# Sample attention: the context products of a step placed ahead of its rotary scores

**Profiler page.** How to read it: one execution, slowest core, us unless ns; L and a number is a source line. 1 busy time by engine, 2 the same in 40 slices (tenths; PEclk the granted TensorE clock), 3 DMA queues, 4 the chain that set the end, 5 groups by cost and what they waited for, 6 DMA issues and landing times. The chain is left out here.

```text
span 2436.2 us, 35363 instructions
## 1 busy us (share of the span) xinstructions
PE 2205.3 (91%) x12338; PEld 1947.5 (80%) x12338; DVE 1324.6 (54%) x2307; ACT 865.6 (36%) x1650; POOL 174.5 (7%) x201
## 2 busy tenths in 40 slices
PE   4799999999984698799779998988999999999998
PEld 2688888888874487788679998767999999999997
DVE  3477887887872366655444222325445444444544
ACT  2245554555552354566441111213112122111211
POOL 0001111011000000343200000000000000000000
PEclk8799999999995799899979999897999999999999
DMA  2231222222200310000031111311111111001102
GB/s 99 76 91 49 60 60 61 60 60 58 62 11 19 110 45 8 14 5 1 16 115 44 44 35 35 122 43 35 36 49 55 34 34 69 34 34 45 58 34 78
DMA packets 134069, 121.82 MB, mean 50 GB/s; under 512 B 47223, under 2 KB 118872, under 8 KB 133903
## 3 DMA queue, kind: packets, MB, share of 16 engines
q1 hardware_dynamic: 132023, 114.15, 15.7%
q0 software_dynamic: 1888, 5.73, 0.7%
HBM read 113.09 MB, written 6.00 MB: 49 GB/s over the span
## 5 line engine op out<-in xcount | busy, mean ns | idle before, releaser
L103 PE MATMUL ps<-hh,f_w1h 128*128 128x384 f32 (+1 forms) x768 | 251.7, 328 | 6.0 <-DVE f_w1l L1805 6.0
L105 PE MATMUL ps<-hh,f_w1l 128*128 128x384 f32 (+1 forms) x768 | 251.5, 327 | 0.0
L104 PE MATMUL ps<-hl,f_w1h 128*128 128x384 f32 (+1 forms) x768 | 251.4, 327 | 0.0
L795 ACT ACTIVATE sq<-ps 128x512 f32<-128x512 f32 x256 | 151.9, 597 | 231.5 <-PE ps L105 208.4
L1829 DVE TENSOR_TENSOR oT<-oT,ps 128x512 f32<-128x512 f32 x256 | 171.6, 685 | 106.9 <-PE ps L105 106.9
L1792 ACT ACTIVATE f_z<-ps 128x384 f32<-128x384 f32 (+1 forms) x96 | 45.5, 474 | 507.1 <-PE ps L105 507.1
L860 DVE TENSOR_REDUCE ss<-sq 128x8 f32<-128x512 f32 x256 | 170.8, 681 | 99.8 <-ACT sq L795 98.7
L103 PE MATMUL ps<-w_ukh,cTh 128*128 128x512 f32 x512 | 215.5, 421 | 2.1 <-ACT sq L795 2.1
L105 PE MATMUL ps<-w_ukh,cTl 128*128 128x512 f32 x512 | 203.2, 397 | 0.0
L104 PE MATMUL ps<-w_ukl,cTh 128*128 128x512 f32 x512 | 203.2, 397 | 0.0
L104 PE MATMUL ps<-f_w2l,f_zh 128*128 128x512 f32 x512 | 199.9, 390 | 0.0
(11 more groups left out here) (373 smaller groups left out, 4873.7 us busy)
## 6 DMA issues: line engine op xcount, KB each, us to landing
c_ring<-in_cache_kv_latent SPq DMA_DIRECT2D x256, 128.0 KB, 2.0
f_raw<-in_w_ff SPq DMA_DIRECT2D x32, 1024.0 KB, 7.4
m_raw<-in_w_in SPq DMA_DIRECT2D x20, 512.0 KB, 4.0
kr_ring<-in_cache_k_rope SPq DMA_DIRECT2D x256, 16.0 KB, 1.8
fp_x<-in_x_prompt SPq DMA_DIRECT2D x8, 512.0 KB, 3.6
nx_x<-in_x_prompt SPq DMA_DIRECT2D x8, 512.0 KB, 4.4
o_raw<-in_w_o SPq DMA_DIRECT2D x16, 256.0 KB, 3.4
oT<-in_x_prompt POOLq DMA_DIRECT2D x1, 4096.0 KB, 17.4
```

The costliest lines, as they stand in the source:

```text
L103: nc.tensor.matmul(out, lh, rh, start=first, stop=False)
L104: nc.tensor.matmul(out, lh, rl, start=False, stop=False)
L105: return nc.tensor.matmul(out, ll, rh, start=False, stop=last)
L795: nc.scalar.activation(sq[:, j % 2, :], ps[:, 3 + j % 2, :], ACT.Square).then_inc(S["sq"], 1)
```

**Starting point.**

| | before |
|---|---|
| time, median of 3 runs | 2438.81 us |
| profiled execution: its own time / its span | 2438.15 / 2436.2 us |
| PE busy (share of the span) | 2205.3 us (91%) |
| DVE busy | 1324.6 us (54%) |
| ACT (ScalarE) busy | 865.6 us (36%) |
| mean granted clock of TensorE, whole span | 0.945 |
| sample attention: first to last square of up-projected keys | 93.4 to 722.9 us |

**Computes.**

```python
c_all = cache_kv_latent[pt]            # 32 pages of 128 keys, 256 latent values each (+ new rows)
k = mla_keys(c_all, kr_all, w_uk, g_kn_nope, g_kn_rope)   # up-projected and RMS-normalised keys
s = jnp.einsum('qhd,khd->hqk', qi, k) * SCALE
p = jax.nn.softmax(jnp.where(mask, s, -inf), axis=-1)
ctx = jnp.einsum('hqk,kr->qhr', p, c_all)                 # the context products
out = jnp.einsum('qhr,rhv->qhv', ctx, w_uv)
```

**Patch.** In the program of PE, the call of `context()` moves from between the second and the third page of a step to ahead of the rotary scores, after the transposes and the fold. In the steps without scores, at the end of the loop, its place stays the same.

```diff
             if (k - LAG - 1) % GS == GS - 1 and valid(LAG + 1):
                 pe.wait_ge(S["ctx_copied"], seq_of(lap, k, LAG + 1) + 1)
                 nc.tensor.matmul(ps[0:HQ, 7, 0:KV + 1], B["fold"][:], craw[:], start=True, stop=True).then_inc(S["folded"], 1)
+            if valid(LAG):
+                context()
             if valid(1):
                 p1 = (k - 1) % 2
                 b = seq_of(lap, k, 1)
...
                 for j in range(GP):
-                    if j == 2 and valid(LAG):
-                        context()
                     if valid(2) or j >= 2:
                         pe.wait_ge(S["sq"], 4 * g + (j - 5))
                     keys = slice(j * P, (j + 1) * P)
...
                 last.then_inc(S["scored"], 1)
-            elif valid(LAG):
-                context()
```

**After the run.** Run time went up by 2.0%.

| | before | after |
|---|---|---|
| time, median | 2442.09 us (4 runs) | 2492.27 us (4 runs, 2487.96 to 2498.79) |
| ratio, 95% interval | | 1.0205 (1.017 to 1.0241) |
| profiled execution: time / span | 2438.15 / 2436.2 us | 2498.79 / 2496.8 us |
| PE busy | 2205.3 us | 2230.7 us |
| DVE busy | 1324.6 us | 1324.6 us |

The kernel became slower by some 50 us, 2.05%. DVE and ACT do the same work in the same busy time.

A forecast was written before the change was run, and what follows sets the result against it. The prediction took TensorE to bound the stage, busy 617.8 of 640 us. It added 31 us at six sequence boundaries and 5 us at the first sequence, 36 us, and predicted 2475 us, range 2460 to 2492 us.

The forecast's parts named there:

- The main cause: At a sequence boundary, the context product placed first waits for low probabilities and normalised context; slower by over 0.5%: chance 0.93.
- The wait itself: At six sequence boundaries, 3.83 us idle TensorE plus 1.34 us delay, 31 us; first sequence 5 us; sum 36 us.
- the case that the slip of VectorE's work is absorbed: At sequence boundaries, the 1.34 us delay of exponential and probabilities costs nothing; the loss is only some 26 us.
- The step that failed: the clock: Behind the idle stretches at sequence boundaries, TensorE's clock may be lowered; some 10 us more lost, outside the 36 us sum.
- the likeliest case: Over the seven sequence boundaries, 31 us at six and 5 us at the first, 36 us lost; 2475 us.
- The slip of the exponential: In the step before a boundary, pages come 1.59 us later; with 0.25 us to spare, the exponential slips 1.34 us.
- Ordinary steps at zero: In steps away from sequence boundaries only TensorE's order changes, its total stays; squares and reductions end in time; zero loss.
- The strongest way to no loss: At boundaries, DVE and ACT run ahead during the stall, the fold's and later waits vanish, TensorE catches up; near 2440 us.

**Why the prediction was right in its cause and wrong in its size.**

**The main cause.** The first context product of a sequence waits for the normalised context of the sequence before it (in the first sequence, for its low probabilities). This happens once in eight steps, at a sequence boundary, seven times in the stage. Before the change TensorE filled that time with the rotary scores and two pages; placed first, the product holds them all up. With the new order in that one step of eight and the old one elsewhere, the kernel took 2477.11 us against 2440.32 before; with the new order in the six middle steps alone it took 2439.61 us, no measurable difference. The forecast of a slower kernel for this reason held. In the traces the seven boundary steps are 52.2 us longer after the change; 35.9 us of that are the wait, and 16.3 us the lowered clock of TensorE behind it.

**The wait itself: right.** Forecast were 5.17 us at six boundaries and some 5 at the first, for which no row was given; 36 us in all. With TensorE kept at its full clock through the stall by added products that no result uses, the six boundary steps after the first were longer than before by 5.2 to 5.6 us and the first by 3.7, 35.9 us together. The time was 2477.17 us, 36.9 us above the kernel before. That this comes so near the 36 us is in part luck: in the two traces the other steps of the sequences were some 5 us longer, and the two steps that start a new pass of the loop over the ring 5.8 us shorter, as waits of 2.10 and 1.77 us there were missing beside the added products, and a lowered clock in one of the two (0.87 over the step). For the case that the slip of VectorE's work is absorbed, the forecast named a loss of some 26 us; by its own terms, six times 3.83 and 5, it is 28.

**The step that failed: the clock.** The sum of the likeliest case held the wait only; the clock stood beside it as a possible 10 us more, with no row for its size. It fell at each of the seven boundaries: the granted clock was 0.73 to 0.82 over the boundary step, where before it was 1.00. At one of them, with waits of 2.76 and 3.59 us and only the fold between them, the context products and scores behind ran at the lower level for some 6 us (370.66 to 376.84 us of the trace), with matmuls of 512 columns starting 0.43 us apart, twice the 0.23 us that they take otherwise. With the stall filled by added products it was as long as before, 7.54 against 7.53 us from the last transpose to the first context product, and the clock stayed at 1.00: the boundary steps of the trace were 16.3 us shorter. The median of the time fell by 15.1 us, which can hold some of the 6.15 us that the added products also took away in the two steps that start a new pass of the loop. The term was both left out of the sum and set too low; with 16 us in place of nothing the sum of 36 us is 52 us, as far as the time lies above the median of 13 runs before. So the time, 2492.27 us, came out just beyond the upper end of the range, 2492 us.

The Trainium skill, "TensorE: Matmul & The Clock Gate", in "Part 1: The HAM clock gate" and its section "Wait — 56ns, not 53.3ns?", describes the array's clock as gated to 1.2 GHz when idle and 2.4 GHz when busy, and states for 512 columns a distance from start to start of 426.7 ns at the lower level and 215.7 ns at the higher. The trace agrees for the lower level, with 0.43 us behind the stall. For the higher it shows 0.23 us, somewhat more than the page's figure, and the measurement decides.

**The slip of the exponential: right as a mechanism, small only without the clock.** Forecast was that the later context of a sequence's last step delays the exponential, and all behind it, by 1.34 us. From the transposes of that step to the exponential the traces show 7.07 us before and 8.56 us after, a slip of 1.49 us. It acts at the six boundaries behind the first, as the step ahead of the first has no context products to move. Its price was twice the 8.9 us that six such slips make: with the order changed in all but the first step of a sequence the kernel took 2457.8 us, and with the last step put back as well 2439.61 us, a difference of 18.2 us. The traces put the difference down to the clock: with the last step of a sequence changed and the first not, the fold waited 2.75 us at each of the six. At five of them the clock of the step fell to between 0.79 and 0.88, and the step was 2.84 to 3.99 us longer than before; at the sixth the clock stayed at 1.00, and the step was 1.27 us longer, near the forecast slip.

**Ordinary steps at zero: borne out in the time.** In the trace they are 0.06 us longer, and the one behind a sequence's maximum on VectorE 0.39 us, because the low latents come late behind it and now are needed sooner: in one such step the first context product starts 254.56 us into the trace after the change, 0.05 us behind the end of the low latents. That is about 0.7 us per sequence, which the time of the kernel with only the middle steps changed does not show. In its trace these steps are 4.1 us longer than before, while the boundary steps are 1.3 us and the two steps that start a new pass of the loop 2.3 us shorter. Why is not shown; one of these two had a clock of 0.87 in the trace of before and 1.00 here.

**The strongest way to no loss did not come about.** It had VectorE and ScalarE run ahead during the stall, so that the wait for the fold would shrink. That wait grew from 8.2 us at the six boundaries to 16.5: it hangs on work of the step before, which the change delayed. With only the first step of a sequence changed, and so nothing delayed in the step before, it was 1.15 to 1.85 us each time, against 2.75 us with the whole change and 1.15 to 1.50 us before.

**What to carry to other kernels.**

In a software pipeline, the products that depend on the longest chain belong behind enough independent work to cover it, and this is set by the one step in a period in which the chain is longest, not by the ordinary ones. Where a stall opens on TensorE, price it twice: the wait, and the lowered clock behind it, which here added some 45% (16.3 on 35.9 us at the boundary steps). To tell the two apart, fill the stall with matmuls that no one waits for, and compare the stretch itself in both traces: the edit may change something elsewhere, as it did here by some 6 us in the steps that start a new pass of the loop.

**What the runs showed of the hardware.**

- The wait for the fold, behind the transposes of a step, was 1.15 to 1.50 us long before the change and left the granted clock at 1.00 at all six boundaries. At 2.75 us, with the order inside that step as before, the clock of the step was 0.79, 0.88, 0.88, 0.79, 0.88 and 1.00.
- Where the loop over the ring starts a new pass, the clock was lowered behind shorter waits: in the kernel before, waits of 0.91 and 1.77 us with only transposes between them came with a clock of 0.87 in that step. After the change, waits of 1.40 and 1.43 us at the same place left it at 1.00, and waits of 0.92 and 1.70 us one pass earlier came with 0.76. So the length of a wait alone did not decide.
- The lower clock outlasted the wait: after 3.59 us of waiting, the matmuls ran at half speed from 370.66 to about 376.8 us.
- VectorE's multiplication of line 842, 128x256 elements, took 0.42 to 0.54 us in 58 steps and 3.24 to 4.39 us in the six that lay beside GpSimd's subtraction of some 4.7 us for 2.9 us or more; in the kernel before, 0.42 to 0.43 us in 58 and 3.53 to 4.26 us in six. These six are last steps of a sequence. What holds it up is not shown. Here is the one ahead of another boundary after the change:

```profile
449.47 4.74 POOL L914 TENSOR_TENSOR prob<-prob,gmax 128x2112 f32<-128x2112 f32 x1 [7.68 <-issue]
...
450.31 4.18 DVE L842 TENSOR_TENSOR prob<-summed,rinv 128x256 f32<-128x256 f32 x1
```
